# A seventh weight buffer, scatters for two pairs at once, a last down product by column halves, and two of three remainders moved from GpSimd to VectorE

### What is the reference?

```python
# T = 336 rows: 272 of the prompt (16 meta + 256) and 64 of the samples (8 x 8); D = 1024
# layer 0: RWKV-7 time mixing, layer norm, _moe, layer norm, shared K/V projection
# layer 1: differential attention on the shared K/V, layer norm, _moe, layer norm
def _moe(x, router_w, router_b, w_gate, w_up, w_down):   # 16 experts of width 512
    s = sigmoid(xt @ router_w)
    ...                                # best of 4 groups, then the 2 best experts in it
    gates = jnp.einsum('nk,nke->ne', wts, jax.nn.one_hot(eidx, N_EXPERTS, dtype=f32))
    y = jnp.zeros_like(xt)
    for e in range(N_EXPERTS):
        h = jax.nn.silu(xt @ w_gate[e]) * (xt @ w_up[e])
        y = y + gates[:, e:e + 1] * (h @ w_down[e])
    return y.reshape(B, T, D)
x = _layernorm(DEEPNORM_ALPHA * x + _moe(...), post_ln[l, 1, 0], post_ln[l, 1, 1])
```

### What was edited?

- A seventh weight buffer is used in the expert stages, so that the 48 matrices of a layer go round seven buffers; its first load waits for the rows' turn at the start of the stage. From the second pair on, both halves of one matrix are loaded before its partner's.
- The scatters of pairs (0, 1), (2, 3) and (4, 5) are done together: four matmuls accumulate in PSUM before one add. Pairs 6 and 7 keep a scatter each. `yy` and `sg` get a second set of rows; to make room `HT` shares `HS`, and the buffers of the overflow path share others.
- The last pair's down product goes by column halves, and so do its weights' loads (the down matrices of that pair), its `yy`, its scatter and its adds.
- GpSimd keeps remainder 0. VectorE takes remainder 2 before it waits for the ranks and remainder 1 after it has released the counts; the gather takes the high parts first and the remainders in the order 0, 2, 1.

The diff, without the renumbered semaphores and the overflow path's new names of buffers:

```diff
+TURNS = [(0, 1), (2, 3), (4, 5), (6,), (7,)]
+ROWS = [0, 1, 0, 1, 0, 1, 0, 0]
...
+            for first in (L_MOE0, L_MOE1):
+                if first <= n < first + 6 * PAIRS:
+                    i = (n - first) % (NSLOT + 1)
+                    return NSLOT if i == NSLOT else (first + i) % NSLOT
             return 0 if n == 5 else n % NSLOT
 
         def slot(n):
-            return A[:, slot_no(n) * SLOT:(slot_no(n) + 1) * SLOT]
+            o = seventh if slot_no(n) == NSLOT else slot_no(n) * SLOT
+            return A[:, o:o + SLOT]
 
         def w_in(n):
             return slot(n).rearrange("p (k n) -> p k n", k=NC)
...
+        seventh = base + 7 * NC * T
         rT, kT_, vT_, sgT, T1, T2, T3 = [chan(cut(NC * T)) for _ in range(7)]
         lora0 = top[0]
         dw1 = cut(512).rearrange("p (k n) -> p k n", k=NC)
...
-        YY = [exact(f"yy_{part}", D)[0][:, :] for part in ("hi", "lo")]
-        SG = exact("sg", T)[0][:, :]
-        SelO = exact("sel_over", 3 * CAP)[0][:, :].rearrange("p (t n) -> p t n", t=3)
-        oXg = cut(D).rearrange("p (c n) -> p c n", c=NC)
-        oHS, oHT, oYY, oSG = cut(F_), cut(F_), cut(D), cut(T)
-        assert top[0] <= base + 7 * NC * T + 4 * D
+        HS, HH = cut(F_), cut(F_)
+        HT = HS
+        YY = [[exact(f"yy0_{part}", D)[0][:, :] for part in ("hi", "lo")],
+              [nc.alloc_sbuf_tensor_at(f"yy1_{part}", [P, D], FR, offset=arena_at + 4 * (base + D * i))[:, :]
+               for i, part in enumerate(("hi", "lo"))]]
+        sg1, oSG = exact("sg1", T)
+        SG.append(sg1[:, :])
+        assert top[0] <= seventh
+        SelO = nc.alloc_sbuf_tensor_at("sel_over", [P, 3 * CAP], FR, offset=arena_at + 4 * sel_at)[:, :].rearrange("p (t n) -> p t n", t=3)
+        oXg = Xg[0].rearrange("p c n -> p (c n)")[:, 0:D].rearrange("p (c n) -> p c n", c=NC)
+        oYY = Xg[0].rearrange("p c n -> p (c n)")[:, D:2 * D]
+        oHS, oHT = HS, HT
         top[0] = base + 7 * NC * T + 4 * D
         rw = cut(NC * E_).rearrange("p (c n) -> p c n", c=NC)
         rwg = cut(NC * 32).rearrange("p (c n) -> p c n", c=NC)
...
+
+        def parts(s):
+
+            if s < len(TURNS) - 1:
+                return [(t, hf) for t in range(3) for hf in range(2)]
+            return [(t, hf) for hf in range(2) for t in range(3)]
 
         def wide(n, k):
...
                     def after_all():
                         sp.wait_ge(*over("o_add", NOV * (layer + 1) - 1, 6))
                     overflow(sp, layer, "sp", block, before, after_all)
 
+                def free(i, half):
+                    if i == NSLOT:
+                        if half == 0:
+                            sp.wait_ge(S("tile_mm"), 3 * (layer + 1))
+                    elif i > NSLOT:
+                        j, k = (i - NSLOT - 1) // 6, (i - NSLOT - 1) % 6 // 2
+                        sp.wait_ge(S(("gate_mm", "up_mm", "down_mm")[k]), 2 * (PAIRS * layer + j) + 1 + half)
+                    elif half == 0:
+                        if layer == 0 and i == 0:
+                            sp.wait_ge(S("z_ready"), after("z_ready", 8))
+                        if layer == 0 and i >= 4:
+                            sp.wait_ge(S("pw_lo"), 8)
+                        if layer == 1 and i < 4:
+                            sp.wait_ge(S("s_av"), UNITS - SB + max((5, 6, 8, 7)[0 if i < 2 else 2:i + 1]))
+                        if layer == 1 and i >= 4:
+                            sp.wait_ge(S("pw_lo"), 40)
+
                 for j in range(PAIRS):
-                    g = PAIRS * layer + j
                     for k in range(3):
                         if j == PAIRS - 1 and k == 1:
                             more_blocks()
-                        for half in range(2):
-                            for e in range(2):
-                                m = 2 * k + e
-                                if j:
-                                    if e == 0:
-                                        sp.wait_ge(S(("gate_mm", "up_mm", "down_mm")[k]), 2 * g - 1 + half)
-                                elif half == 0:
-                                    if layer == 0 and m == 0:
-                                        sp.wait_ge(S("z_ready"), after("z_ready", 8))
-                                    if layer == 0 and m >= 4:
-                                        sp.wait_ge(S("pw_lo"), 8)
-                                    if layer == 1 and m < 4:
-                                        sp.wait_ge(S("s_av"), UNITS - SB + max((5, 6, 8, 7)[0 if m < 2 else 2:m + 1]))
-                                    if layer == 1 and m >= 4:
-                                        sp.wait_ge(S("pw_lo"), 40)
-                                fetch(n0 + m, 2 * j + e, k, S(f"w_{('full', 'rest')[half]}{(n0 + m) % NSLOT}"),
-                                      slice(half * (SLOT // 2), (half + 1) * (SLOT // 2)))
+                        for e, half in ((0, 0), (1, 0), (0, 1), (1, 1)) if j == 0 or (j, k) == (PAIRS - 1, 2) else ((0, 0), (0, 1), (1, 0), (1, 1)):
+                            i = 6 * j + 2 * k + e
+                            if j == PAIRS - 1 and k == 2:
+                                free(i, 1)
+                                cols = slice(512 * half, 512 * half + 512)
+                                src = wd[bass.ds(2 * j + e, 1)].rearrange("a (p k) n -> p (a k) n", p=P)
+                                sp.dma_start(w_down(n0 + i)[:, :, cols], src[:, :, cols]
+                                             ).then_inc(S(f"w_{('full', 'rest')[half]}{slot_no(n0 + i)}"), 16)
+                                continue
+                            free(i, half)
+                            fetch(n0 + i, 2 * j + e, k, S(f"w_{('full', 'rest')[half]}{slot_no(n0 + i)}"),
+                                  slice(half * (SLOT // 2), (half + 1) * (SLOT // 2)))
 
             experts(0, L_MOE0)
...
-            def remainders(l):
-
-                for t in range(3):
-                    n = TOK[t][1]
-                    pool.wait_ge(S("xtm_hi"), 3 * l + t + 1)
-                    lo, hi = [XTM[h][t][0:n, :].rearrange("t (k p) -> t p k", k=NC) for h in (1, 0)]
-                    pool.tensor_tensor(lo, YT[0:n, t, :].rearrange("t (p k) -> t p k", k=NC), hi.bitcast(F32), ALU.subtract
-                                       ).then_inc(S("xtm_lo"), 1)
-
-            remainders(0)
-            pool.wait_ge(S("yt_ready"), 1)
+            def remainder(l):
+
+                pool.wait_ge(S("xtm_hi"), 3 * l + 1)
+                lo, hi = [XTM[h][0].rearrange("t (k p) -> t p k", k=NC) for h in (1, 0)]
+                pool.tensor_tensor(lo, YT[:, 0, :].rearrange("t (p k) -> t p k", k=NC), hi.bitcast(F32), ALU.subtract
+                                   ).then_inc(S(f"first_lo{l}"), 1)
+
+            remainder(0)
+            pool.wait_ge(S("sc_mm"), added(0, 2, 6))
             gains(0, 1)
             pool.wait_ge(S("ln_x"), 6)
             ld(aconst, cd[:, aconst0:aconst0 + nA], "in_aconst")
...
 
-                for c in (2 * i, 2 * i + 1):
-                    for t, (t0, k) in enumerate(TOK):
-                        for h in range(2):
-                            m = mm(ps[:, i % 2, QUAD * (c % 2):QUAD * (c % 2) + QUAD], XTM[h][t][0:k, P * c:P * c + P],
-                                   SelF[q % 2][0:k, t].rearrange("p e s -> p (e s)"), t + h == 0, t + h == 3)
+                for h, t in ((0, 0), (0, 1), (0, 2), (1, 0), (1, 2), (1, 1)):
+                    t0, k = TOK[t]
+                    if q % 4 == 0 and i == 0 and h and t:
+                        pe.wait_ge(S("xtm_lo"), 2 * (q // 4) + (1 if t == 2 else 2))
+                    for c in (2 * i, 2 * i + 1):
+                        o = QUAD * (c % 2)
+                        m = mm(ps[:, i % 2, o:o + QUAD], XTM[h][t][0:k, P * c:P * c + P],
+                               SelF[q % 2][0:k, t].rearrange("p e s -> p (e s)"), h == t == 0 and c == 2 * i, h == t == 1 and c == 2 * i + 1)
                 m.then_inc(S("xg_mm"), 1)
...
-            def scatter(l, j):
-
-                g = PAIRS * l + j
-                pe.wait_ge(S("yh_ready"), 2 * g + 2)
-                pe.wait_ge(S("yl_ready"), 2 * g + 2)
+            def scatter(l, s):
+
+                g = PAIRS * l + TURNS[s][-1]
                 pe.wait_ge(S("sg_ready"), g + 1)
-                for t, (t0, k) in enumerate(TOK):
-                    for hf in range(2):
-                        wait(pe, S("add_done"), added(l, j, 2 * t + hf - 1) if j or t else 0)
+                for i, (t, hf) in enumerate(parts(s)):
+                    t0, k = TOK[t]
+                    ready = 2 * g + 2 if s < len(TURNS) - 1 else 2 * g + 1 + hf
+                    pe.wait_ge(S("yh_ready"), ready)
+                    pe.wait_ge(S("yl_ready"), ready)
+                    wait(pe, S("add_done"), added(l, s, i - 1) if s or i > 1 else 0)
+                    for j in TURNS[s]:
                         for h in range(2):
```

(171 more changed lines are left out.)

2 lines of the change are left out of this document (1 added, 1 removed).

### What does the profiler show before the change?

One profiled execution on the slowest core, in us unless ns is written; L12 is line 12 of the kernel. 1 busy time (PEld: TensorE's weight loads), 2 busy tenths in 40 slices (PEclk: granted clock), 3 DMA queues, 4 the chain that ended last, 5 costly groups with the idle time before them and its releaser, 6 DMA issues.

```text
span 1228.0 us, 23535 instructions
## 1 busy us (share of the span) xinstructions
PE 1083.3 (88%) x10193; PEld 742.6 (60%) x10194; DVE 562.1 (46%) x1100; ACT 357.6 (29%) x720; POOL 81.4 (7%) x105
## 2 busy tenths in 40 slices
PE   4989988999889679999999899999788599999994
PEld 3877988889746444444433799877456444444442
DVE  5856536556384652222222844575345622222225
ACT  3436434343222411111101534463424211111102
POOL 2002100010000200000000112202000100000000
PEclk8999979999898889999999899999979699999997
DMA  9503100021053739999999704454923099999991
GB/s 327 211 15 69 41 25 3 3 44 31 24 180 124 295 128 422 422 420 421 421 421 405 268 1 173 161 191 150 352 91 137 3 414 422 421 421 421 421 387 43
DMA packets 55179, 274.16 MB, mean 223 GB/s; under 512 B 5169, under 2 KB 5690, under 8 KB 29986
## 3 DMA queue, kind: packets, MB, share of 16 engines
q1 hardware_dynamic: 45088, 237.58, 48.0%
q0 software_dynamic: 9360, 34.72, 8.8%
q10 hardware_dynamic: 626, 0.32, 0.1%
HBM read 266.18 MB, written 6.46 MB: 222 GB/s over the span
## 4 chain that ended last, share of the span: by engine, by line
PE 77%; DVE 14%; ACT 3%; issue 2%; DVEq 1%; DMA 1%; SPq 0%; POOLq 0%; ACTq 0%; POOL 0%
PE ps L711 71%; DVE arena L2196 1%; DVE arena L2209 1%; ACT arena L1426 1%; PE ps L852 1%; PE ps L1315 1%; DVE arena L1864 1%; DMA arena<-in_cache_k 1%; ACT arena L1429 1%; PE ps L1157 1%; DVE pwr_lo L1870 1%; PE ps L1058 1%; DMA arena<-in_x_prompt 1%; DVE arena L2287 0%; DVE arena L1964 0%
## 5 line engine op out<-in xcount | busy, mean ns | idle before, releaser
L711 PE MATMUL ps<-arena 64*64 64x64 f32 (+10 forms) x7348 | 616.7, 321 | 62.2 <-DVE arena L2309 25.2
L711 PEld LDWEIGHTS ps<-arena 64*64 64x64 f32 (+4 forms) x7348 | 338.9, 140 | 318.1 <-issue 234.3
L1429 ACT COPY arena<-ps 128x512 f32<-128x512 f32 (+7 forms) x294 | 121.1, 432 | 388.2 <-PE ps L711 176.6
L2209 DVE TENSOR_TENSOR arena<-arena,ps 128x512 f32<-128x512 f32 x16 | 17.1, 1070 | 172.0 <-PE ps L711 172.0
L2218 DVE SCALAR_TENSOR_TENSOR yy_lo<-ps,arena,yy_hi 128x512 fp32r<-128x512 f32 x32 | 22.6, 747 | 114.1 <-ACT yy_hi L1426 114.1
L1426 ACT ACTIVATE arena<-ps,arena 128x256 f32<-128x256 f32 (+5 forms) x96 | 45.5, 507 | 84.3 <-PE ps L711 54.5
L1426 ACT ACTIVATE pw_hi<-arena 128x1024 fp32r<-128x1024 f32 x40 | 42.0, 1057 | 89.5 <-PE ps L711 83.2
L711 PE MATMUL ps<-px_hi,pw_hi 128*128 128x336 f32 x192 | 63.0, 328 | 2.6 <-DVE px_lo L2097 1.4
L711 PE MATMUL ps<-px_lo,pw_hi 128*128 128x336 f32 x192 | 61.5, 320 | 0.0
L711 PE MATMUL ps<-px_hi,pw_lo 128*128 128x336 f32 x192 | 61.4, 320 | 0.0
L711 PE MATMUL ps<-yy_hi,sg 128*128 128x512 f32 (+1 forms) x96 | 46.8, 487 | 16.1 <-DVE arena L2196 11.4
(11 more groups left out here) (228 smaller groups left out, 1461.9 us busy)
## 6 DMA issues: line engine op xcount, KB each, us to landing
arena<-in_moe_w_gate SPq DMA_DIRECT2D x64, 1024.0 KB, 12.8
arena<-in_moe_w_up SPq DMA_DIRECT2D x64, 1024.0 KB, 16.1
arena<-in_moe_w_down SPq DMA_DIRECT2D x64, 1024.0 KB, 10.7
arena<-in_rwkv_w_rkv SPq DMA_DIRECT2D x6, 2048.0 KB, 19.6
arena<-in_w_kv_shared SPq DMA_DIRECT2D x4, 2048.0 KB, 20.3
arena<-in_cache_k POOLq DMA_DIRECT2D x16, 512.0 KB, 4.7
arena<-in_cache_v POOLq DMA_DIRECT2D x16, 512.0 KB, 6.7
arena<-in_rwkv_w_out SPq DMA_DIRECT2D x2, 2048.0 KB, 10.4
```

What stands on the lines that cost most here:

```text
L711: return pe.matmul(out, lhsT, rhs, start=start, stop=stop)
L1429: return act.copy(out, in_)
L2209: tt(HH.rearrange("p (k q) -> p q k", k=NF), HS.rearrange("p (q k) -> p q k", k=NF), bank(3).rearrange("p (q k) -> p q k", k=NF), ALU.mult ...
```

### What were the times without the change?

| | us |
| --- | --- |
| median of 3 runs (lowest to highest) | 1229.22 (1228.1 to 1233.59) |
| the profiled execution, its time | 1230.01 |
| its span | 1228.0 |
| PE busy | 1083.3 (88%) |
| DVE busy | 562.1 (46%) |
| ACT busy | 357.6 (29%) |
| POOL busy | 81.4 (7%) |

### What did the forecast say?

TensorE and the weight stream, side by side at their limits, were taken to bound the expert stages. 12.5 us per layer there and 1 for the tail, 27 in all, gave 1202 us, range 1190 to 1217.

### What happened to the run time?

Faster: a run takes 1.1% less time than it did.

The changed kernel takes 1218.38 us (median of 4 runs, 1217.86 to 1221.83), the kernel before 1231.05 us (4 runs, 1228.1 to 1233.59); the ratio is 0.9891 with a 95% interval of 0.9862 to 0.9919. It is 12.7 us faster by the medians, where 27 were forecast, and it lies outside the range of 1190 to 1217. One later execution, of the kernel with all three remainders on GpSimd, took 1587.87 us at a granted clock of 0.646 and is in no ratio.

A forecast was written before the change was run, and what follows sets the result against it.

The forecast's parts named there:

- Routing: Routing chain ahead of the experts: 4.7 us back on VectorE, 0.9 lost to a remainder there, net 3.8 us per layer.
- The scatter: Expert stages on TensorE: four matmuls to an add hide waiting for VectorE, 1.7 us for six pairs, 10 us per layer.
- The stream's slack: Expert stage's end: stream, gaining 8.8 us, has 5.8 us to give before the last down product; TensorE's 14 just about fits.
- The order of the loads: Weight loads in the expert stages: loading one matrix whole before its partner takes back one or two microseconds.
- The seventh buffer: Weight stream: one 2.1 MB matrix loaded ahead of the expert stage gains the stream 5.0 us.
- The tail: Behind the last turn: 2.3 us of waiting for yy go, the layer norms' chain stays; 1 us per layer gained.

### Why was the prediction wrong by half?

**The cause of the measured outcome.** TensorE's own work in the expert stages shrank by over 10 us per layer, but the weight stream, at 422 GB/s without a pause, could not follow: in the last pair TensorE waits 3.85 and 3.65 us (layers 0 and 1) for the up weights and then computes for some microseconds at the lower clock. From the turn of pair 6 to that of pair 7 (a pair's turn is the transpose ahead of its down product) the time grew from 26.5 to 33.5 and 33.0 us, so 6.9 and 6.5 us per layer were given back, and 6.6 and 8.2 us came off up to that turn where the forecast had 12.5. With 3.9 MB per layer less to transfer (15/16 of one pair's down weights), and nothing else altered, these waits were gone, the stretch from first gate product to last turn fell from 216.4 and 216.2 to 209.1 us in each layer, and the kernel took 1204.0 us (ratio 0.9761). Pair 7's up loads of layer 1 were issued at the same distance from the first gate product, 170.9 us, and landed within 20.9 us instead of 29.0.

**Routing: right in mechanism, slightly over in size.** Forecast: 4.7 us come back on VectorE, 0.9 go to the remainder there, 3.8 net. The slow operations went from 2.43 and 2.73 us to 0.17 each. The remainder took 1.89 us, not 1.2, and cost about 1.5 on the path. The stretch from the rows' turn to the first gate product fell by 3.1 and 3.0 us. With the three remainders back on GpSimd the kernel took 1224.48 us against a kernel before of 1232.56, ratio 0.9935. The two slow operations end at 957.12 and 959.93 us, and the two GpSimd operations, back to back from 954.20 for 5.70 us, at about 957.05 and 959.90. The Trainium skill, page "SBUF — State Buffer", section "Who interferes with whom", says that a VectorE instruction with two SBUF inputs contends with a GpSimd one that reads SBUF, and that the shared port pair is an exclusive lock. By that rule the trace agrees for the first, a tensor_tensor. The second is a tensor_scalar with one input, which by the same section of the Trainium skill contends in its two-port modes alone; no run here shows the mode that it had.

**The scatter: right, and somewhat under.** Forecast: 10 us per layer for TensorE. Up to the turn of pair 6 it gained 10.5 and 11.8 us, of which three joint scatters at 6.0 us instead of twice 4.5 are 9.0; some 1.5 of layer 1 are a slower pair of the kernel before (31.25 us between turns against 29.75 in layer 0, at a clock of 0.94). A kernel with the scatters apart, all else as changed, needed 221.7 and 221.1 us from first gate product to last turn and never waited for weights; against the 209.1 us with the lighter stream that is 12.6 and 12.0 us.

**The stream's slack: the step that failed.** The prediction let the stream gain 8.8 us, found 5.8 us between its end and the last down product, and concluded that TensorE's 14 us just about fit, with one or two microseconds lost. The sizes of that sum were wrong, and one term was missing. Issue and landing of the last half of pair 7's up weights in layer 1, before and after, with the run of 96 matmuls before:

```profile
L504 SPq DMA_DIRECT2D arena<-in_moe_w_up x1: 575/575/575, 1168.4 to 1168.4; - x1
DMA to landing us min/median/max: 18.9/18.9/18.9
...
L526 SPq DMA_DIRECT2D arena<-in_moe_w_up x1: 327/327/327, 1150.0 to 1150.0; - x1
DMA to landing us min/median/max: 28.1/28.1/28.1
```

```profile
1173.64 20.85 PE L711 MATMUL ps<-arena 128*64 128x512 f32 x96
```

First, the end of the stream is not the load that binds. Before the change this half landed at 1187.3, and TensorE came to it at about 1191.0, behind 80 matmuls of 0.217 us from 1173.64: 3.7 us of slack, not 5.8. After the change it landed at 1178.1, and TensorE would have come to it at about 1174.6, behind 80 matmuls from 1157.18. So the weights came 9.2 us earlier and TensorE 16.4, and the difference of 7.2 is 3.5 more than the slack. In the new order of the loads TensorE stopped a little ahead of that, at the first half of the second up matrix, and waited 3.65 us. Of the 9.2 and the 16.4, 1.7 are only layer 1's earlier turn: the stream gained 7.5 and not 8.8, TensorE 14.7 and not 14. The stream's part is smaller because routing gave it 3.0 and not 3.8 us; over the 30 us from the first gate product it moved 333 GB/s, against 348 before, which is another 1.1 us. Second, no term held the price behind the wait: 30 matmuls took 8.78 us at a granted clock of 0.57 for 4 us, where 30 like them took 7.08 at a clock of 1.00 in the kernel with six buffers. Wait and price, 3.65 and 1.7 us, are most of the 6.5 us. What decides whether the clock falls stays open: with six buffers it fell behind waits of 2.33 and 2.69 us and did not behind 2.60 and 2.82 us.

**The order of the loads** was charged with one or two microseconds. With both matrices' first halves loaded first again, 1.0 us per layer came back: the stage then had three waits of 1.1 to 1.4 us and no fall of the clock. The kernel took 1217.3 us, ratio 0.9855, which can't be told from the change.

**The seventh buffer: right.** Forecast: 5.0 us per layer to the stream. Without it alone the kernel took 1229.55 us (ratio 0.9967), 4.1 and 4.3 us more per stage. Some 70% of the gain need it (0.9967 against 0.9891).

**The tail: right.** Forecast: 1 us per layer off the stretch behind the last turn. In layer 1, to the end, it fell by 0.9 us, and in layer 0, to the next projection, by 0.8; with the last pair's down product, loads and scatter as in the other pairs, the tail was 1.1 us longer than in the changed kernel.

**The level.** The profiled execution after the change also reaches its first expert stage 4.4 us late, with less granted clock on the way, in code that the change leaves alone; kernels with the same code there started that stage between 411.9 and 417.7 us. It explains a part of the distance to 1202 in one execution, and is no effect of the change.

### What carries over to other kernels?

Where an engine and a transfer stream both run at over 97% of a stage (before the change TensorE was busy in 174.7 of the 180 us from 985 to 1165, and the DMA share was 1.01), a gain on one is worth what the other can follow, so a sum has to be kept for each: when the last operand that each product needs lands, from issue and landing of that load and not from the stream's end, and when the engine would ask for it. What starts the stream earlier (routing, a buffer more to fill ahead) reached the end nearly in full here, 3 and 4 us per layer, while 12 us of the engine's own time brought 5. One buffer more showed no gain while the scatters stood apart (221.7 and 221.1 us from first gate product to last turn, against 219.9 and 221.4 before with six buffers), and 4 us per layer once the engine was faster.

### What did the runs show of the hardware?

- TensorE's granted clock fell after a wait of 3.65 us (0.57 over the next 4 us) and did not where the same lack of data came as waits of 1.08, 1.30 and 1.37 us (1.00 throughout). The length of the wait does not settle it: with six buffers the clock fell behind waits of 2.33 us (0.68 over 5 us) and 2.69 us (0.72 over 4 us), and stayed at 1.00 behind 2.60 and 2.82 us. The price was 1.7 us on 30 matmuls (8.78 against 7.08 us).
- A VectorE operation on 128x12 elements takes 0.17 us alone and 2.43 to 2.74 us beside a GpSimd tensor_tensor of 2.85 us. Copies from PSUM on VectorE beside another such GpSimd operation (946.96 to 949.83 in the changed kernel) took 0.29 and 0.49 us, as elsewhere.
- While the last pair's down matrices were loaded in column halves the stream moved 386 and 387 GB/s (1176 to 1185), with row halves 421 (1176 to 1186 in that kernel).
- The stream averaged 422 GB/s over 190 us (985 to 1175, changed kernel). The Trainium skill, page "DMA: Bandwidth & Descriptors", section "Where 436 GB/s comes from", says that from HBM to SBUF the HBM side binds, at about 358 GB/s, and calls a measured 425 GB/s near the rate of the fabric. The measured rate here is above the first and agrees with the second.
